# Near attention in row and column tiles by pairs of heads and grid rows, with the bias from the host, and the decay's softplus chain in the near stage

## The edit

In the attention a unit is now one pair of heads and two grid rows, so there are 8 units d instead of 16. The queries of one head and two rows (64 channels by 128 queries) are the stationary side, without the block of zeros (`qs` replaces `qbd`). Scores are taken in two halves c of 512 keys; in each the two heads use the upper and the lower 64 rows of the array. The values are now the stationary side, 64 columns for each head, and `prt` the moving one, so that the two heads fill the left and the right 64 columns of the array and the output appears already turned; "turn output" and its copies are gone. Because of that the weights are scaled before they are transposed: VectorE takes the reciprocal and GpSimd multiplies `pr` ("scale"). A unit is now spread out in `ORDER`: its weights are transposed and its values taken while the next unit's scores run, and its output is multiplied by the gate another unit later.

The bias with all masks comes from the host as 8 tiles of 768 KB, loaded by SP into the single buffer `bm` once the scores of the unit before have been read; table, masks and bias on GpSimd are gone.

The decay's chain moves from the early stage into the near stage, in five parts behind pieces 22, 26, 27, 29 and 30. In the early stage the filter tiles that were interleaved with `turn` now all come ahead of it.

```diff
@@ ORDER @@
+DECAY_AT = [22, 26, 27, 29, 30]
-UNITS = NB * OROWS
+UNITS = NB * OROWS // 2
+QP = 2 * GW
...
 at = len(PIECES) - 1
+if at in DECAY_AT:
+    ORDER.append(("decay", DECAY_AT.index(at)))
...
-held = []
 for p in range(NB):
     for kind in ("k", "v", "q"):
-        piece(kind, p, between=held)
-        held = []
+        piece(kind, p)
+        if kind == "k" and p:
+            ORDER.append(("output", 2 * p - 2))
     ORDER.append(("turn values", p))
-    for i in range(OROWS):
-        u = OROWS * p + i
-        ORDER.append(("scores", u))
-        if u:
-            ORDER.append(("turn output", u - 1))
-        piece(*rest.pop(0), between=[("turn weights", u)])
-        if i == OROWS - 1 and p + 1 < NB:
-            held = [("values", u)]
-        elif u == 0:
-            ORDER.append(("values", u))
-        else:
-            piece(*rest.pop(0), between=[("values", u)])
-ORDER.append(("turn output", UNITS - 1))
+    for r in range(2):
+        d = 2 * p + r
+        ORDER.append(("scores", (d, 0)))
+        piece(*rest.pop(0))
+        if r and d > 1:
+            ORDER.append(("output", d - 2))
+        ORDER.append(("scores", (d, 1)))
+        if d:
+            ORDER.append(("turn weights", (d - 1, 0)))
+        ORDER.append(("exp", (d, 0)))
+        piece(*rest.pop(0))
+        if d:
+            ORDER.append(("turn weights", (d - 1, 1)))
+        ORDER += [("exp", (d, 1)), ("bias", d + 1), ("scale", (d, 0))]
+        piece(*rest.pop(0))
+        ORDER.append(("scale", (d, 1)))
+        if d:
+            ORDER.append(("values", d - 1))
+piece(*rest.pop(0))
+ORDER += [("output", UNITS - 2), ("turn weights", (UNITS - 1, 0))]
+piece(*rest.pop(0))
+ORDER.append(("turn weights", (UNITS - 1, 1)))
+piece(*rest.pop(0))
+ORDER.append(("values", UNITS - 1))
+piece(*rest.pop(0))
+ORDER.append(("output", UNITS - 1))
@@ early stage @@
-act.wait_ge(sp_exp, 1)
-s_.activation(sp[:, 1, :], sp[:, 0, :], ACT.Exp, scale=-1.0).then_inc(sp_exp, 1)
 windows(6, 12)
 modulation(2)
-windows(12, 14)
+windows(12, NFT)
 modulation(3)
...
 ins.then_inc(full_done, 1)
-windows(14 + u, 15 + u)
...
-for s in range(8):
+for s in range(10):
     generate(s)
 columns(0)
 modulation(5)
-for s in range(8, 12):
+columns(1)
+for s in range(10, 14):
     generate(s)
 modulation(6)
-columns(1)
-generate(12)
-generate(13)
+for s in range(14, NFT):
+    generate(s)
 modulation(7)
 columns(2)
 columns(3)
 for u in range(2 * NOWN):
     turn(u)
-    generate(14 + u)
...
-for s in range(6):
-    window_tile(s)
-dve.wait_ge(sp_exp, 2)
-st(v.tensor_scalar(sp[:, 3, :], sp[:, 1, :], 2.0, None, ALU.add))
...
-st(v.tensor_scalar(decay[:, :, 1], sp[:, 3, :], 8.0, None, ALU.mult))
-for s in range(6, 14):
+for s in range(NFT):
...
 for u in range(2 * NOWN):
-    window_tile(14 + u)
     split(u)
@@ near stage, SP @@
-sp_.dma_start(rowm[:, :, :].rearrange("p a b -> p (a b)"), a["row_mask"]).then_inc(vec_land, 16)
-sp_.dma_start(mask[:, :], a["col_mask"]).then_inc(vec_land, 16)
+def bias(d):
+    after(sp_, psc_read, 2 * d)
+    sp_.dma_start(bm[:, :, LC:], a["bias"][d]).then_inc(bm_in, 16)
+bias(0)
...
+if what == "bias" and n < UNITS:
+    bias(n)
@@ near stage, GpSimd @@
-def table(p):
-    after(pool, bm_done, OROWS * p)
-    pool.dma_start(bt[:, :, :].rearrange("p a b -> p (a b)"), a["rpb"][p]).then_inc(bt_land, 16)
-def masks(p):
-    pool.wait_ge(bt_land, 16 * p + 16)
-    pool_steps.on(pool)(g.tensor_tensor(bt[:, :, :], bt[:, :, :], mask[:, :].unsqueeze(1).to_broadcast([P, NDR, GW]), ALU.add))
-def bias(u):
-    after(pool, nm_done, u - 1)
-    first = NKH - 1 - OROWS - u % OROWS
-    g.tensor_tensor(bm[:, u % 2, LC:].rearrange("p (a b) -> p a b", b=GW), bt[:, first:first + KROWS, :],
-                    rowm[:, u % OROWS, :].unsqueeze(2).to_broadcast([P, KROWS, GW]), ALU.add).then_inc(bm_done, 1)
...
-        table(0)
-    if n == 4:
-        pool.wait_ge(vec_land, 80)
-        pool.wait_ge(zeros_out, 32)
-        masks(0)
-        bias(0)
-if what == "scores" and n + 1 < UNITS:
-    if (n + 1) % OROWS == 0:
-        masks((n + 1) // OROWS)
-    bias(n + 1)
-    if (n + 2) % OROWS == 0 and n + 2 < UNITS:
-        table((n + 2) // OROWS)
...
+pool.wait_ge(inv_done, 2 * d + h + 1)
+g.tensor_scalar(pr[:, h, :], pr[:, h, :], q[:, 4:5], None, ALU.mult).then_inc(scaled, 1)
@@ near stage, TensorE @@
 elif what == "scores":
-    p, i = divmod(n, OROWS)
+    d, c = n
+    p, r = divmod(d, 2)
     pe.wait_ge(near_read, max(all_read("q", p), all_read("k", p)))
-    after(pe, nm_done, n)
-    for c in range(2):
-        mm = pe.matmul(psc[:, c, :], qbd[:, p % 2, i, :], kt[:, p % 2, c * CH:(c + 1) * CH], start=True, stop=True)
+    after(pe, psc_read, 2 * d + c)
+    for h in range(2):
+        x = slice(DH * h, DH * h + DH)
+        mm = pe.matmul(psc[:, h, :], qs[x, p % 2, r * QP:(r + 1) * QP], kt[x, p % 2, c * CH:(c + 1) * CH], start=True, stop=True)
     mm.then_inc(s_mm, 1)
...
-    pe.wait_ge(vk_read, 2 * (n // OROWS + 1))
+    d, h = n
+    pe.wait_ge(scaled, 2 * d + h + 1)
+    after(pe, pt_read, 2 * turned)
+    pe.wait_ge(vk_read, 2 * values_turned)
     for c in range(NEAR // P):
-        mm = pe.transpose(ppt[:, c // 4, (c % 4) * P:(c % 4 + 1) * P], pr[:, n % 2, c * P:(c + 1) * P], ident[:, :])
+        mm = pe.transpose(ppt[:, c // 4, (c % 4) * P:(c % 4 + 1) * P], pr[:, h, c * P:(c + 1) * P], ident[:, :])
     mm.then_inc(p_mm, 1)
+    turned += 1
 elif what == "values":
-    pe.wait_ge(pt_read, 2 * (n + 1))
-    after(pe, on_done, n)
+    d = n
+    pe.wait_ge(pt_read, 4 * (d + 1))
+    after(pe, yb_done, d - 1)
     for c in range(NEAR // P):
-        mm = pe.matmul(po[:, 0:P], prt[:, n % 2, c * P:(c + 1) * P], vk[:, n // OROWS % 2, c, :],
-                       start=(c == 0), stop=(c == NEAR // P - 1))
+        for h in range(2):
+            x = slice(DH * h, DH * h + DH)
+            mm = pe.matmul(po[x, d % 2 * QP:(d % 2 + 1) * QP], vk[:, d // 2 % 2, c, x], prt[:, h, c * P:(c + 1) * P],
+                           start=(c == 0), stop=(c == NEAR // P - 1))
     mm.then_inc(pv_mm, 1)
-elif what == "turn output":
-    pe.wait_ge(on_done, n + 1)
-    after(pe, yb_done, n)
-    pe.transpose(po[:, P:2 * P], on[:, n % 2, :], ident[:, :]).then_inc(ot_mm, 1)
@@ near stage, ScalarE @@
-act.wait_ge(zeros_out, 32)
-after(act, s_mm, OROWS * (t - 1))
-for h in range(2):
-    x = slice(DH * h, DH * h + DH)
-    ins = s_.mul(qbd[x, t % 2, :, x], src[x, :].rearrange("p (i c) -> p i c", c=GW), DH ** -0.5)
+after(act, s_mm, 4 * (t - 1))
+ins = s_.mul(qs[:, t % 2, :], src, DH ** -0.5)
...
+elif what == "decay" and n == 1:
+    act.wait_ge(sp_exp, 1)
+    s_.activation(sp[:, 1, :], sp[:, 0, :], ACT.Exp, scale=-1.0).then_inc(sp_exp, 1)
...
-elif what == "scores":
-    act.wait_ge(nm_done, n + 1)
-    after(act, p_mm, n - 1)
-    q = row_stat[:, n % 2, :]
-    s_.activation(pr[:, n % 2, :], ss[:, :], ACT.Exp, bias=q[:, 1:2], accum_out=q[:, 2:3]).then_inc(exp_done, 1)
+elif what == "exp":
+    d, h = n
+    act.wait_ge(nm_done, 2 * d + h + 1)
+    after(act, p_mm, 2 * (d - 1) + h + 1)
+    q = row_stat[:, d % 2, h, :]
+    s_.activation(pr[:, h, :], ss[:, h, :], ACT.Exp, bias=q[:, 2:3], accum_out=q[:, 3:4]).then_inc(exp_done, 1)
...
-s_.copy(prt[:, n % 2, CH:], ppt[:, 1, :]).then_inc(pt_read, 1)
+d, h = n
+act.wait_ge(p_mm, 2 * d + h + 1)
+act.wait_ge(zeros_out, 32)
+after(act, pv_mm, d)
+s_.copy(prt[:, h, CH:], ppt[:, 1, :]).then_inc(pt_read, 1)
@@ near stage, VectorE @@
+elif what == "decay" and n == 0:
+    st(v.tensor_scalar(sp[:, 2, :], lam[:, :], -1.0, None, ALU.mult))
+    v.tensor_tensor(sp[:, 0, :], lam[:, :], sp[:, 2, :], ALU.max).then_inc(sp_exp, 1)
+elif what == "decay" and n == 2:
+    dve.wait_ge(sp_exp, 2)
+    st(v.tensor_scalar(sp[:, 3, :], sp[:, 1, :], 2.0, None, ALU.add))
+    st(v.reciprocal(sp[:, 4, :], sp[:, 3, :]))
...
+elif what == "decay" and n == 3:
...
+elif what == "decay" and n == 4:
...
+st(v.tensor_scalar(decay[:, :, 0], sp[:, 3, :], -8.0, None, ALU.mult))
+st(v.tensor_scalar(decay[:, :, 1], sp[:, 3, :], 8.0, None, ALU.mult))
...
 elif what == "scores":
-    q = row_stat[:, n % 2, :]
-    dve.wait_ge(s_mm, n + 1)
-    dve.wait_ge(bm_done, n + 1)
-    after(dve, exp_done, n)
-    after(dve, on_done, n - 1)
+    d, c = n
+    dve.wait_ge(s_mm, 2 * d + c + 1)
+    if c == 0:
+        dve.wait_ge(bm_in, 16 * d + 16)
+        dve.wait_ge(zeroed, 3)
+        after(dve, exp_done, 2 * d)
     dve.nop(nofuse=True)
-    st(v.tensor_tensor_reduce(ss[:, :], psc[:, :, :].rearrange("p a b -> p (a b)"), bm[:, n % 2, :], 1.0,
-                           -3e38, ALU.add, ALU.max, q[:, 0:1]))
-    v.tensor_scalar(q[:, 1:2], q[:, 0:1], -1.0, None, ALU.mult).then_inc(nm_done, 1)
+    x = slice(c * CH, (c + 1) * CH)
+    for h in range(2):
+        ins = v.tensor_tensor_reduce(ss[:, h, x], psc[:, h, :], bm[:, h, x], 1.0, -3e38, ALU.add, ALU.max,
+                                     row_stat[:, d % 2, h, c:c + 1])
```

(76 more changed lines are left out.)

80 lines of the change are left out of this document (35 added, 45 removed).

## The computation

```python
# (B) each latent query sees an 8 x 16 window of the grid, with a bias, and all 256 context tokens
s_loc = einsum('bqhd,brkhd->bhqrk', q_row, k_band) + where(col_ok, rpb[...], -inf)
s_ctx = einsum('bqhd,bchd->bhqc', q_row, k_ctx)
p = softmax(concatenate([s_loc, s_ctx], -1))
yb = p_loc @ v_band + p_ctx @ v_ctx              # 8 heads of 64 channels
# (A) the decay of the recurrence
log_a = -8 * r * softplus(-lam)
```

## Where the time went without the edit

| | us |
|---|---|
| time, median of 3 runs | 1105.18 |
| lowest and highest run | 1096.93, 1125.28 |
| the profiled execution | 1091.58 |
| its span on the slowest core | 1089.8 |
| spans of the 8 cores in it | 1072.6 to 1089.8 |
| PE busy | 941.0 (86%) |
| DVE busy | 657.0 (60%) |
| ACT busy | 526.0 (48%) |
| POOL busy | 450.7 (41%) |

### Profiler output for the unedited kernel

The page is one execution under the profiler, slowest core; times in us unless marked ns, Lnnn a source line. Parts: engine busy times, 40 slices in busy tenths (PEclk is TensorE's granted clock), DMA queues, the critical chain, the costliest instruction groups (busy, mean ns, idle before and its releaser), DMA issues. The chain is left out here.

```text
span 1089.8 us, 16381 instructions; the slowest of 8 cores (1072.6 to 1089.8 us)
## 1 busy us (share of the span) xinstructions
PE 941.0 (86%) x5986; PEld 822.5 (75%) x5986; DVE 657.0 (60%) x1137; ACT 526.0 (48%) x1017; POOL 450.7 (41%) x337
## 2 busy tenths in 40 slices
PE   4668889789989999979997989989989769996796
PEld 1228778678878878979897888879968757775784
DVE  4746862783742642354554682764946847988586
ACT  5546646443555645343445736637446243222451
POOL 0435312231231232253453562743825224776582
PEclk9759899999999999989999998989989879999898
DMA  9937543443453534469644242233320255540481
GB/s 267 338 138 231 171 140 126 144 130 103 143 171 128 166 109 134 136 204 309 209 138 126 70 127 68 96 100 117 88 69 20 107 188 181 186 155 1 122 270 39
DMA packets 88030, 157.05 MB, mean 144 GB/s; under 512 B 9864, under 2 KB 53706, under 8 KB 86797
## 3 DMA queue, kind: packets, MB, share of 16 engines
q1 hardware_dynamic: 85902, 148.27, 43.0%
q0 software_dynamic: 2048, 7.73, 1.9%
HBM read 123.47 MB, written 32.51 MB: 143 GB/s over the span
## 5 line engine op out<-in xcount | busy, mean ns | idle before, releaser
L184 PE MATMUL pb<-uh,wh 128*128 128x260 f32 x768 | 229.2, 298 | 5.7 <-POOL ul L1328 4.5
L186 PE MATMUL pb<-uh,wl 128*128 128x260 f32 x768 | 222.7, 290 | 0.0
L185 PE MATMUL pb<-ul,wh 128*128 128x260 f32 x768 | 222.5, 290 | 0.0
L184 PE MATMUL pp<-uh,wh 128*128 128x256 f32 (+2 forms) x544 | 177.7, 327 | 18.9 <-DVE wl L967 9.0
L782 POOL TENSOR_TENSOR wl<-wide,wh 128x1024 fp32r<-128x1024 f32 x28 | 68.4, 2442 | 262.7 <-ACT wh L877 262.7
L185 PE MATMUL pp<-ul,wh 128*128 128x256 f32 (+2 forms) x544 | 172.1, 316 | 0.0
L186 PE MATMUL pp<-uh,wl 128*128 128x256 f32 (+2 forms) x544 | 172.0, 316 | 0.0
L184 PEld LDWEIGHTS pb<-uh,wh 128*128 128x128 f32 x768 | 150.7, 196 | 11.1 <-DVE wl L1476 6.0
L185 PEld LDWEIGHTS pb<-ul,wh 128*128 128x128 f32 x768 | 151.4, 197 | 0.7 <-issue 0.2
L186 PEld LDWEIGHTS pb<-uh,wl 128*128 128x128 f32 x768 | 150.7, 196 | 0.0
L1328 POOL TENSOR_TENSOR ul<-ur,uh 128x260 fp32r<-128x260 f32 x120 | 103.7, 887 | 82.4 <-ACT uh L1410 58.5
(11 more groups left out here) (281 smaller groups left out, 2037.5 us busy)
## 6 DMA issues: line engine op xcount, KB each, us to landing
wide<-in_w_in SPq DMA_DIRECT2D x58, 512.0 KB, 3.9
ur<-u_dram SPq DMA_DIRECT2D x60, 260.0 KB, 3.2
wm<-in_w_mod SPq DMA_DIRECT2D x8, 1024.0 KB, 10.0
wide<-in_x SPq DMA_DIRECT2D x16, 512.0 KB, 4.1
u_dram<-tok SPq DMA_DIRECT2D x32, 256.0 KB, 2.4
wide<-in_near SPq DMA_DIRECT2D x10, 512.0 KB, 8.0
wide<-in_lru_gate SPq DMA_DIRECT2D x8, 640.0 KB, 6.5
filt_dram<-filt POOLq DMA_DIRECT2D x18, 256.0 KB, 3.9
```

What stands on the lines that cost most here:

```text
L184: pe.matmul(bank, wh, xh, start=first, stop=False)
L185: pe.matmul(bank, wh, xl, start=False, stop=False)
L186: return pe.matmul(bank, wl, xh, start=False, stop=last)
```

## Expected

TensorE was taken to set the attention stretch. Matmul time -21.3 us, waits -2, before the attention -3.7, early stage -3: -30 us, 1061.6 from the profiled execution or 1075 from the median, taken as 1070, range 1046 to 1100.

## On the chip

The edit saved 3.3% of the run time.

The changed kernel takes 1059.7 us (1058.7 to 1062.0), a ratio of 0.967 to the kernel before with an interval of 0.963 to 0.971, so some 36 us less. All times and ratios are of fast runs: runs in which one die showed a lower granted clock and took longer (e3: 1106.1 us, 0.83 against 0.93) are left out, as is one of the kernel before, 1125.3 us, which lifts the median of its four to 1101.1. The forecast was 1070, with a range of 1046 to 1100 and a chance of 0.68 for faster by over 2%. The profiled execution took 1058.7 us, 32.9 less than the one before the change.

What follows compares the result with a forecast made beforehand.

Steps and rivals of the forecast that it cites:

- Scores and values: Attention matmuls: the two heads' tiles run side by side, scores -13.7 us and values -14.3 us.
- Changes of the tile shape: Attention, TensorE: 44 changes between groups of scores and values, 0.19 us of empty array each, +8.4 us.
- The rule that spoke against the column tiles: Value tiles: weights load under a running matmul only where row groups differ; the two heads' value tiles share theirs.
- The rival of 1083 us: Values: the rule on weight loads holds, 128 loads exposed at about 0.10 us, 13 us; chance 0.12.
- Waits: TensorE's waits in the attention: 20.5 us before, 19 after (12, 6 and 1 by pairs of heads), -2 us.
- GpSimd's scaling: Attention: 16 scalings of 1024 elements on GpSimd, taken at 1.2 us each, hidden; 19 us if uncovered.
- The bias loads: Attention: 8 loads of 768 KB cost 0; 20 us would show if a load took twice as long.
- The decay: Near stage: 26 instructions join VectorE's queue; ten at piece 29 delay unit 1's copies up to 3 us, within waits.
- The early stage: Filter tiles ahead of turn: the stage ends near 76 us instead of 78.96, -3 us (0 to -6).
- The gates: Before the attention: without masks and bias on GpSimd, TensorE's 6.6 us wait ahead of piece 7 shrinks, -3.7 us.
- The sum: Whole kernel: -21.3 us matmul time, -2 waits, -3.7 before the attention, -3 early stage, -30 us in all.
- rival of hidden waits: Attention: the order hides more, waits fall from 20.5 to 5 us instead of 19; 1056 us, chance 0.22.

Runs made afterwards that it cites:

- e3: Changed kernel with the last four filter tiles of the early stage put back between the turn units, the decay staying in the near stage: 1064.4 us.
- e1: Changed kernel with the two heads' value matmuls no longer alternating, all eight blocks of one head, then all of the other: 1065.9 us.
- e4: Changed kernel with each piece's convolution, statistics and decay instructions placed behind the maxima, copies and reciprocals before the next piece in VectorE's queue: 1056.7 us.
- e8: Changed kernel with the ain and x0 pieces spread over all eight units, as the third piece of each: 1062.5 us.
- e11: Changed kernel with the decay's chain in the early stage and the ain and x0 pieces behind k and v, two pieces between a unit's steps: 1064.3 us.
- e2: Changed kernel with the decay's chain back in the early stage, the filter tiles keeping their new order: 1054.8 us, ratio 0.964 to the kernel before.
- e7: Kernel before the change with GpSimd's first mask and bias at piece 13 instead of 4: 1090.0 us, ratio 0.9945.
- e9: Changed kernel with decay's chain early, ain and x0 pieces third per unit, VectorE's convolutions and statistics deferred, no piece behind last values: 1066.8 us.
- e5: Changed kernel with the attention's steps unit by unit, not overlapped with the next; does not compute the layer: 1114.7 us, ratio 1.017 to before.

## Afterwards

### Why the prediction was right, and where not

- **Scores and values** held. On the profiled cores the scores' groups add up to 18.9 us for 27.8 and the values' to 16.9 for 28.8; with the few groups at half clock (last section) at full speed, 17.0 and 15.2. The forecast was 13.8 and 14.3 and 8.4 of changes of the tile shape, 36.5 us; with some 3 us that the changes cost the work ahead of the groups (next point) it is 35. e1 shows the mechanism for the values; for the scores only the records that start together do.
- **Changes of the tile shape** were sized rightly: the scores' 1.06 us hold 0.20 beside the 0.86 of streaming, the values' 1.90 hold 0.15, and ahead of a group stand 0.09 to 0.17. For the 24 groups that is some 7.5 us.
- **The rule that spoke against the column tiles** does not hold here. A list in the Trainium skill, TensorE: Matmul & The Clock Gate, Part 3 (The mechanism) lets a weight load overlap matmuls in flight only in other row groups; a paragraph above it names the background weight buffer as a second case. In the group at 335.75 us the weight loads behind the first four start within 3 ns of a matmul in the same rows and run beside it, and a pair of records takes 0.109 us, no more than a single one in e1. The rival of 1083 us is out, and the trace of before could have told: in its plain pieces a load of all 128 rows starts at 284.040 us, 2 ns behind a matmul over the same rows that runs to 284.318.
- **Waits**: forecast 19 us left, measured 17.7, the longest where it was said. By pairs of heads it is 9.5 us in the first, 7.4 in the second and 0.9 in the others, for 12, 6 and 1. For unit 1 the reason was VectorE's queue as walked. That such waits come from the order of this queue and not from its load, as the prediction read the rows of before, did not hold: e4 and e8 to e11 show that another order moves them and does not remove them.
- **GpSimd's scaling** was mis-sized: 1.2 us taken, bounds 0.96 to 2.44, measured 3.02 (last section). That it is hidden was right, and so the sum did not suffer.
- **The bias loads** cost nothing, as said: 6.3 us each, and the maxima waited for PE alone.
- **The decay** had no term of its own in the near stage; it was counted within the waits as up to 3 us, and e2 measures 3.5. Its shadow in the early stage was right.
- **The early stage** gave 2.75 us on the profiled cores for 3 forecast, but by two errors that cancel: VectorE ended at 75.9 us, not 74, as the modulation came at 64.8 us behind the four more tiles, 3.9 later where 1 was said, and the stage ended 0.3 us behind it, not 2. That is luck. Over all cores it is 5.8 us, since the profiled core of before was one of the earlier ones. The step that failed is taking the stage's start from one core, where the cores of before lie between 78.0 and 87.0 us.
- **The gates** gave 5.0 to 5.8 us for 3.7 forecast; e7 shows 3.5 of it, and the rest stays open.
- **Missed: the end of the stage**, +1.9 us. ACT and SP of the changed kernel there:

```profile
428.97 0.37 ACT L881 COPY gstage<-pp 128x256 f32<-128x256 f32 x1 [0.52 <-PE pp L174]
431.72 1.04 ACT L1400 CAST wh<-wide 128x1024 fp32r<-128x1024 f32 x1 [2.38 <-PEq L673]
```

```profile
428.48 1.21 SPq L699 DMA_DIRECT2D sig_dram<-gstage  x2
431.71 0.81 SPq L1234 DMA_DIRECT2D rg<-in_w_in  x2
```

The new order ends with a gate piece. Its store is issued at 429.37 us and lands at 431.17 in the trace, and the next stage starts 0.54 us behind; before, the last values and their turn covered the store. e9 put the values last again and kept the gap: its last store, issued at 434.25 us, took 3.0 us to land, and the last product with the gate was done at 436.05.

**The sum** was 30 us. The profiled executions differ by 32.9, but by the ratio it is some 36, and so it is by the stages over all cores: 5.8 early, 5.8 in the gates and 27.2 in the attention, less 1.9 at the end. The sum had 3, 3.7, 23.3 and nothing. In the attention of the profiled cores, 27.3 us shorter, the scores gave 8.9 us, the values 11.9, the idle time 3.1 and the turned output 1.0 for 1.7. Another 4.3 came from the pieces (2.9) and the weights' transposes (1.4), for which the sum had no term. The pieces' share is mostly the clock: before the change the pieces behind waits of 5.1, 3.4 and 2.2 us took 1.1 to 1.3 us longer each, at a granted clock of 0.50 to 0.64, and after it one does, by 1.2. The transposes' share stays open; the transposes of the token tiles, which stand ahead of most groups, took 1.9 more.

The 1070 lay 10 us high: some 6 are the sum, and 4 the base of 1100, which stands above the 1096 that the ratio gives. With 1059.7 the time lies nearer to the 1056 of the rival of hidden waits, but its condition, 5 us of waits, did not come: 17.7 were left.

### What to carry to other kernels

Two heads of 64 on a 128-row array pay at once, by row tiles (the upper and lower 64 rows) for the scores and column tiles (the left and right 64 columns) for the values. The instructions of the two tiles have to alternate in the queue; this was tried for the values alone. The new form has a longer vector chain behind shorter matmuls: without overlap with the next unit it was 19 us slower than the kernel before (e5). A chain may be moved out of a stage only after one has looked at what it stands in: here it stood in a wait for a transfer and was free, and it was not free where it went.

### What the runs showed of the hardware

**The clock after a wait.** Busy time behind the wait of 7.2 us of the changed kernel (columns as in the earlier trace rows):

```profile
202.40:206.00 3.60, 3.52 (x11) 2.04 (x12) 3.42 (x7) 0.00 (x0) 1.49 (x1) 0.50 0.45 170
206.00:210.00 4.00, 4.00 (x26) 4.00 (x25) 3.41 (x20) 0.59 (x1) 0.00 (x0) 0.67 0.00 0
210.00:217.00 7.00, 7.00 (x61) 7.00 (x61) 4.79 (x11) 5.82 (x12) 2.37 (x1) 1.00 0.53 190
```

PE had stood idle for 7.2 us. The granted clock was 0.50, the 1.2 GHz level, when it came back, 0.67 on average over the next 4 us, and then 1.00, the 2.4 GHz level. Scores took 2.0 us instead of 1.06, the transposes 1.6 instead of 0.85, the piece 7.0 instead of 5.8: 2.9 us on top of the wait.

**GpSimd's scaling**, group by line of the changed kernel:

```profile
L766 POOL TENSOR_SCALAR pr<-pr,row_stat 128x1024 f32<-128x1024 f32 x16 | 48.4, 3022 | 54.9 <-DVE row_stat L1056 54.9
```

It is slower than GpSimd's subtraction of two tensors of that size, 2.41 us, and nearly three times VectorE's 1.09.

**VectorE beside GpSimd.** DVE and POOL of the changed kernel:

```profile
173.74 0.16 DVE L979 TENSOR_TENSOR sq<-est 128x2 f32<-128x2 f32 x1
...
174.53 2.39 DVE L979 TENSOR_TENSOR sq<-est 128x2 f32<-128x2 f32 x1
```

```profile
174.50 2.40 POOL L748 TENSOR_TENSOR wl<-wide,wh 128x1024 fp32r<-128x1024 f32 x1 [13.50 <-ACT wh L841]
```

The same instruction, 0.16 us at 173.74, took 2.39 and ended with GpSimd's. The Trainium skill, SBUF — State Buffer, Who interferes with whom, says that a VectorE instruction with two SBUF inputs and a GpSimd instruction that reads SBUF exclude each other for the whole instruction; this pair agrees.
